# More homes for the key, value and probability tiles of a streamed attention

**Profiler page.** The page is one execution under the profiler, slowest core; times in us unless marked ns, Lnnn a source line. Parts: engine busy times, 40 slices in busy tenths (PEclk is TensorE's granted clock), DMA queues, the critical chain, the costliest instruction groups (busy, mean ns, idle before and its releaser), DMA issues.

```text
span 2107.4 us, 50519 instructions; the slowest of 8 cores (2096.3 to 2107.4 us)
## 1 busy us (share of the span) xinstructions
PE 1946.7 (92%) x17458; PEld 1063.8 (50%) x17458; DVE 1040.4 (49%) x1873; ACT 1498.4 (71%) x1930; POOL 383.8 (18%) x478
## 2 busy tenths in 40 slices
PE   6899989898869999989999999999999999999997
PEld 1445544444435555555555555555555555444443
DVE  5476777767736665666312332232224223564564
ACT  2445545466559999999999999999999997322231
POOL 2243342433213233222100010000000100101111
PEclk9999999999979999999999999999999999999999
DMA  9957767546576888865522242424424532311321
GB/s 253 214 157 190 206 198 245 172 131 195 127 219 175 210 205 192 217 183 146 148 76 88 73 137 74 131 78 137 132 75 125 158 95 75 130 61 60 121 80 40
DMA packets 157971, 301.92 MB, mean 143 GB/s; under 512 B 24744, under 2 KB 90696, under 8 KB 154504
## 3 DMA queue, kind: packets, MB, share of 16 engines
q0 software_dynamic: 52512, 156.43, 26.8%
q1 hardware_dynamic: 104352, 140.12, 23.5%
q10 hardware_dynamic: 864, 2.15, 0.4%
HBM read 227.12 MB, written 85.20 MB: 148 GB/s over the span
## 4 chain that ended last, share of the span: by engine, by line
PE 57%; ACT 5%; issue 3%; DMA 3%; DVE 2%; POOL 0%; SPq 0%; DVEq 0%; ACTq 0%; POOLq 0%
PE a_S L1513 20%; PE a_O L1536 10%; PE z_pf L1636 9%; ACT a_pT L1697 4%; PE z_pf L1622 3%; PE z_pf L1607 3%; DMA a_V<-V_d 3%; PE a_S L1636 2%; PE a_S L1607 2%; PE a_S L1622 1%; PE a_O L1636 1%; PE z_pf L1566 1%; PE a_O L1607 1%; PE a_O L1622 1%; DVE z_x L1830 1%
## 5 line engine op out<-in xcount | busy, mean ns | idle before, releaser
L1697 ACT ACTIVATE a_pT<-a_S 128x1024 bf16<-128x1024 f32 x1056 | 1046.3, 1026 | 64.3 <-PE a_O L1536 25.8
L1513 PE MATMUL a_S<-a_Q,a_K 70*128 70x512 bf16 (+3 forms) x2304 | 644.2, 364 | 51.6 <-ACT a_pT L1697 23.9
L1536 PEld LDWEIGHTS a_O<-a_V,a_pT 128*128 128x128 bf16 x8448 | 395.8, 98 | 223.4 <-issue 8.8
L1536 PE MATMUL a_O<-a_V,a_pT 128*128 128x65 bf16 x8448 | 433.4, 194 | 0.0
L1513 PEld LDWEIGHTS a_S<-a_Q,a_K 70*128 70x128 bf16 x2304 | 196.9, 98 | 272.2 <-issue 138.6
L1802 DVE SCALAR_TENSOR_TENSOR z_t<-z_th,z_pf 128x512 f32<-128x512 bf16 x77 | 52.8, 686 | 206.6 <-PE z_pf L1622 204.5
L660 PE MATMUL p_pf<-p_hT,wu 128*128 128x512 bf16 x512 | 123.6, 397 | 29.7 <-DVE p_Q L819 16.9
L483 POOL TENSOR_SCALAR p_hn<-p_x,p_rstd 128x1024 bf16<-128x1024 f32 x32 | 102.8, 3213 | 197.3 <-DVE p_rstd L835 196.9
L634 PE MATMUL p_pf<-wv,p_hT 128*128 128x512 bf16 x512 | 122.2, 382 | 4.6 <-DVE p_V L818 2.4
L1441 POOL TENSOR_SCALAR z_rstd<-z_ss 128x4 f32<-128x4 f32 (+1 forms) x11 | 2.1, 189 | 645.2 <-ACT z_junk L1669 350.4
L660 PE MATMUL p_pf<-p_hT,wk 128*128 128x512 bf16 x512 | 119.1, 384 | 0.0
(11 more groups left out here) (333 smaller groups left out, 2903.6 us busy)
## 6 DMA issues: line engine op xcount, KB each, us to landing
a_K<-K_d SPq DMA_DIRECT2D x288, 140.0 KB
a_V<-V_d SPq DMA_DIRECT2D x288, 130.0 KB
p_x<-x POOLq DMA_DIRECT2D x56, 512.0 KB, 7.0
z_x<-x POOLq DMA_DIRECT2D x32, 512.0 KB, 7.6
out<-z_x POOLq DMA_DIRECT2D x32, 512.0 KB, 4.6
M_d<-s_M SPq DMA_DIRECT2D x32, 320.0 KB, 4.3
z_mg<-M_d POOLq DMA_DIRECT2D x32, 320.0 KB, 4.3
V_d<-p_V POOLq DMA_DIRECT2D x16, 520.0 KB, 8.5
```

Source lines behind the costliest of these rows:

```text
L1513: mm = pe.matmul(S[a % 2][:, c0:c0 + nq * 128], lhsT=k_t[:, k0:k0 + 128], rhs=q_t[:, i0 * 128:(i0 + nq) * 128], start=(j == 0), stop=(not ...
L1536: mm = pe.matmul(o3[:, i0 + t, :], lhsT=pT[a % 3][:, c0:c0 + 128], rhs=v_t[:, kt - 8 * c, :], start=new, stop=ends)
L1697: act.activation(out=pT[a % 3][:], in_=S[a % 2][:], func=AF.Exp).then_inc(s_exp, 1)
```

**Old kernel.**

| what | us |
|---|---|
| time, median of three runs | 2115.9 |
| the profiled execution's own time | 2108.57 |
| its span on the slowest core (core 7) | 2107.4 |
| spans of the eight cores | 2096.3 to 2107.4 |
| PE busy in matmuls | 1946.7 (92%) |
| ACT busy | 1498.4 (71%) |
| DVE busy | 1040.4 (49%) |
| share of loads of values in the chain that ended last | 3% |

**Reference program.**

```python
h = rmsnorm(x, g_norm[l]) * (1.0 + scale[:, None, :]) + shift[:, None, :]
q, k, v, f_logit, z_a, u, z_b, g_a, g_b = jnp.split(h @ w_in[l], offsets, axis=-1)
log_f = jax.nn.log_sigmoid((f_logit + b_f[l]).astype(jnp.float32))
y_a = forgetting_attention(q, k, v, log_f) * jax.nn.silu(z_a)      # heads folded back
y_b = jax.nn.gelu(s5_ssm(u, ...))
y_b = y_b * jax.nn.sigmoid(y_b @ w_glu[l] + b_glu[l]) * jax.nn.silu(z_b)
merged = jax.nn.sigmoid(g_a) * (y_a @ w_up_a[l]) + jax.nn.sigmoid(g_b) * (y_b @ w_up_b[l])
x = x + gate[:, None, :] * (merged @ w_out[l])
return rmsnorm(x, g_final)

# forgetting_attention, per block i of 128 queries, kend = (i + 1) * 128
s = jnp.einsum('bqhd,bkhd->bhqk', qb, kb).astype(jnp.float32) * scale
s = s + F[:, :, q0:kend, None] - F[:, :, None, :kend]              # F = cumsum(log_f)
s = jnp.where(s_idx[None, :] <= t_idx[:, None], s, neg)
outs.append(jnp.einsum('bhqk,bkhd->bqhd', jax.nn.softmax(s, axis=-1), vb))
```

**Patch.** The key and value tiles get six homes where they had four, and the probability tiles four where they had three. The waits that keep a home from being overwritten move accordingly: the loads of chunk i wait for chunk i-6, and the exponential of slot a for the value products of slot a-4. SyncE's place for the store of a finished group moves from 48 tiles to 64 tiles after the start of the next group, except in the last group, where it stays at 25.

```diff
-    NKV = 4
+    NKV = 6
...
-        pT = [sb(f"a_pT{i}", [128, 1024], BF16) for i in range(3)]
+        pT = [sb(f"a_pT{i}", [128, 1024], BF16) for i in range(4)]
...
-        turned_at = {next(i for i, (g, h, c) in enumerate(chunks) if g == o and chunk_first[i] >= first[8 * o] + (48 if o < NCH - 1 else 25)) for o in range(1, NCH)}
+        turned_at = {next(i for i, (g, h, c) in enumerate(chunks) if g == o and chunk_first[i] >= first[8 * o] + (64 if o < NCH - 1 else 25)) for o in range(1, NCH)}
...
-                            mm = pe.matmul(o3[:, i0 + t, :], lhsT=pT[a % 3][:, c0:c0 + 128], rhs=v_t[:, kt - 8 * c, :], start=new, stop=ends)
+                            mm = pe.matmul(o3[:, i0 + t, :], lhsT=pT[a % 4][:, c0:c0 + 128], rhs=v_t[:, kt - 8 * c, :], start=new, stop=ends)
...
-                    if a >= 3:
-                        act.wait_ge(s_pv, 2 * (a - 2))
-                    act.activation(out=pT[a % 3][:], in_=S[a % 2][:], func=AF.Exp).then_inc(s_exp, 1)
+                    if a >= 4:
+                        act.wait_ge(s_pv, 2 * (a - 3))
+                    act.activation(out=pT[a % 4][:], in_=S[a % 2][:], func=AF.Exp).then_inc(s_exp, 1)
```

**Forecast.** TensorE and ScalarE were taken to bound the attention together, each waiting for the other by turns. From 2115.9 us, 6 us less for ended load waits gave 2110 us, 8 times in 10 between 2100 and 2120.

**After the run.** The edit hardly moved the run time (-0.35%).

The changed kernel took 2110.55 us (median of 21 runs) against 2115.9 us (21 runs). The ratio of the two is 0.9965, 95% interval 0.9954 to 0.9977, which is 4.9 to 9.7 us less, 7.4 us in the middle. Ratios, and averages over several runs, leave out executions in which the cores of one die ran at a lower clock and the time was longer, 8 of the 21 of the changed kernel, whose median without them is 2108.16 us.

The account below looks back on a forecast made before the run.

Parts of the forecast that it names:

- Which waits can go: Attention, TensorE's nine load waits, 21.8 us: the first, 14.6 us, stays; nearly all of the other eight, 7.2 us, end.
- The waits lie on the path in full, 6 to 7 us: Attention: load waits stall TensorE where ScalarE has nothing stored up, so ending them saves about 6 to 7 us.
- The fourth probability home brings nothing: Attention, exponentials: no gain, though the profile puts 25.8 us of ScalarE's idle time down to the value products.
- The later store keeps SyncE's wait for the turned outputs where it was in time: SyncE's store of a finished group: moved later, its wait stays where it was in time; no cost counted.
- The burst of six chunks at the start may cost 5 to 10 us: Stage start: six chunks' loads delay state-space loads and first chunk, 5 to 10 us, ending near 2122 us; slower-by-over-0.5% chance 0.08.
- The two score homes bind what is left: Attention: the pair of score homes binds, 22.0 us of TensorE waiting for the exponential, and this stays.

**Why the prediction was right, and where a term was off.**

The kernel became 0.35% faster, 4.9 to 9.7 us less by the interval of the ratio, where 6 us less was forecast. That the median, 2110.55 us, lies within 1 us of the forecast 2110 is luck: neither the ratio nor the runs are that exact. The main cause is that key and value loads no longer come late. TensorE's waits for them, without the first of the stage, fell from 6.8 to 1.3 us a core, the attention stretch from 1166.0 to 1162.0 us, and six homes for keys and values, with three for the probabilities as before, gave a ratio of 0.9968 where the whole change gave 0.9965. One home fewer, three, with the store of finished outputs moved along, raised those waits to 61.9 us and the time by 4.27%, so the depth of these homes is what moves it.

- **Which waits can go.** It was said that of TensorE's nine waits for key and value loads, 21.8 us on the slowest core, the first, 14.6 us, belongs to the start of the stage and stays, and that nearly all of the other 7.2 us goes. It stayed, 14.5 us on the slowest core. Of the rest 1.3 us a core is left, two short waits per core near the end, where every chunk has only five tiles.
- **The waits lie on the path in full, 6 to 7 us.** For a core this term was too large. The waits fell by 5.5 us on average, not by 6 to 7, since the row was read on one core, and they did not lie on the path in full: near 905 us, where each core had a load wait of 1.7 to 5.7 us, seven of the eight now have one of 0.7 to 0.8 us for a tile of VectorE, which it had covered, 0.7 us a core. Another 0.9 us for the exponential and 0.3 us for a load of the state-space mixer came up too, but may be scatter. TensorE's waits of all kinds fell by 3.7 us and the attention by 4.0 us a core. These are from one execution each, so that the 1.5 us between 5.5 and 4.0 are at the edge of what they can tell; the mean core's span fell by 4.2 us over the runs with six homes for keys and values alone.
- **Nothing was said of the spread between cores.** The time is that of the last core. With four homes for keys and values the load waits fall unevenly; with only the fourth probability home added, two cores with 11.3 and 12.5 us of them ended at 2113.7 and 2115.6 us, and three cores with 2.2 to 3.3 us at 2094.4 to 2101.7. Six homes took 4.2 us off the mean core's span but 8.7 us off the last core's. The standard errors are about 0.5 us for the mean core's spans and 1.0 to 1.2 us for the last core's. The forecast of 6 us stands between the two and met the measured 4.9 to 9.7 us, as it seems, partly because the two errors, too much per core and nothing for the spread, offset each other.
- **The fourth probability home brings nothing.** Right: alone it gave 1.0001, interval 0.9980 to 1.0022. The profile's rows put 23.7 us of ScalarE's idle time a core down to the value products, and 25.9 us with the fourth home, so what they named was not the wait that the home sets. The program's order showed that: the products that free the home are issued before the scores that the exponential needs.
- **The later store keeps SyncE's wait for the turned outputs where it was in time.** That it costs nothing was right, but it mattered less than that: with six homes and the store back at its old place the ratio was 0.9966.
- **The burst of six chunks at the start may cost 5 to 10 us.** It didn't. The value products began at 616.1 us before and at 616.6 us after, and the first wait was 14.6 us before and 14.7 after, on average over the cores.
- **The two score homes bind what is left.** This was read from TensorE's waits for the exponential alone. They stand after the change too, 23.1 us a core where they were 22.2; no run changed the score homes, so it is not shown.

**What to carry to other kernels.**

Count the waits that more prefetch can end with the startup wait taken out, and count them on every core: with a metric set by the last core, a wait of uneven size can be worth more than its mean (here 8.7 us on the last core, 4.2 on the mean one). A wait can also cover another one that ends a little earlier, so that taking it away returns less than its length: here a load wait near 905 us gave way to one of 0.8 us for VectorE on seven of eight cores. An extra home pays only where its wait can end last in the program's order; a row that names the freeing instruction as the releaser isn't proof of that. Loads with just enough lead seem cheap until another stream takes the same DMA engines, as the kernel before suggests: all its 19 load waits between 640 and 1000 us, over eight cores, stood while a load of 1 MB or more from GpSimd's queue was in flight, which was so for 35% of that time. Depth pays unevenly: with one home fewer many more loads came late and the kernel was 4.27% slower, while two more brought 0.35%.

**What the runs showed of the hardware.**

A stall costs more than itself when TensorE's clock falls behind it. With three homes for keys and values in place of four, TensorE's waits for their loads grew by 55.1 us a core and the attention by 90.0 us, and the clock loss, which is 5 us times one minus the granted clock, summed over windows of 5 us, was 54.4 us against 6.6. One wait of 1.9 us was followed by a window of 5 us at 0.50, which is 1.2 GHz. This agrees with the Trainium skill, "TensorE: Matmul & The Clock Gate", section "What's actually happening", by which the clock has a half-rate state and activity releases the engine from it.

The reverse is found only in part. From four to six homes the clock loss went from 6.6 to 5.8 us a core. Outside the stretch from 835 to 920 us it was 1.7 us before, near 805 us and near 1765 us, most of it beside load waits of 1.2 to 3.6 us, and it is 0.0 after, in one execution each; with six homes for keys and values alone two cores still show a fall near 1760 us. Inside that stretch it was 4.9 us before and is 5.8 after. On the slowest core after the change the clock fell with no load wait there. Windows of that core (busy us and count of PE, PEld, DVE, ACT and POOL, then the granted clock, the DMA share and GB/s; a clock between 0.50 and 1.00 is a window with both levels in it), and then what TensorE waited for between 843 and 852 us:

```profile
845.00:850.00 5.00, 3.68 (x40) 2.17 (x39) 4.37 (x7) 4.01 (x5) 2.25 (x4) 1.00 0.97 248
850.00:855.00 5.00, 5.00 (x42) 2.87 (x41) 2.86 (x5) 4.15 (x5) 0.64 (x1) 0.54 1.08 214
855.00:860.00 5.00, 5.00 (x54) 3.08 (x53) 1.83 (x4) 4.04 (x5) 0.72 (x2) 0.78 0.60 151
```

```profile
PE z_pf L1575 <- DVE z_x L1733: 0.8, 1, 0.8
PE a_S L1513 <- ACT a_pT L1697: 0.5, 1, 0.5
```

TensorE was busy 3.68 of 5 us ahead of the fall, with a wait of 0.8 us for VectorE and one of 0.5 us for the exponential. Seven of the eight cores after the change show a fall near 840 us, near 905 us or at both, and so do all eight before it. Near 840 us the wait for VectorE stands ahead of it in both kernels; near 905 us a load wait of 1.7 to 5.7 us stood there before, and the same wait for VectorE after. So the falls near 905 us outlived the load waits. The wait for VectorE doesn't settle it alone: it stands near 840 us on all sixteen cores of the two profiles, and five of them show no fall there. What decides it stays open.
